# Summing squared keys over a head: fp32 products of 64x64 blocks, or a high and a low part with full 128x128 block-diagonal ones in float32r

**Trace summary.** The page is one execution under the profiler, slowest core; times in us unless marked ns, Lnnn a source line. Parts: engine busy times, 40 slices in busy tenths (PEclk is TensorE's granted clock), DMA queues, the critical chain, the costliest instruction groups (busy, mean ns, idle before and its releaser), DMA issues.

```text
span 2318.2 us, 49322 instructions
## 1 busy us (share of the span) xinstructions
PE 2304.5 (99%) x19374; PEld 2103.3 (91%) x19374; DVE 1535.3 (66%) x1974; ACT 1074.1 (46%) x1364; POOL 110.3 (5%) x142
## 2 busy tenths in 40 slices
PE   9999999999999999999999999999999999999998
PEld 9999999999999999998889999899888888888887
DVE  5678877748766666665444866648877877774444
ACT  5543344455444444443444556655444444444343
POOL 2000000012000000000000200012000000000000
PEclk9999999999999999999999999999999999999999
DMA  7554333465666666666665574465566665666664
GB/s 253 173 157 128 115 109 115 129 209 163 195 187 181 186 185 186 184 185 188 189 185 186 154 244 131 122 200 155 186 192 192 182 193 176 192 190 200 190 183 153
DMA packets 115833, 406.94 MB, mean 176 GB/s; under 512 B 13008, under 2 KB 17968, under 8 KB 115312
## 3 DMA queue, kind: packets, MB, share of 16 engines
q1 hardware_dynamic: 110672, 396.03, 55.9%
q10 hardware_dynamic: 5024, 8.87, 1.1%
HBM read 402.70 MB, written 2.15 MB: 175 GB/s over the span
## 4 chain that ended last, share of the span: by engine, by line
PE 96%; DVE 3%; issue 1%; ACT 1%; DMA 0%; DVEq 0%; ACTq 0%
PE ps L1878 25%; PE ps L1880 13%; PE ps L1882 8%; PE ps L1883 8%; PE ps L1884 8%; PE ps L2525 4%; PE ps L2523 4%; PE ps L2524 4%; PE ps L2069 3%; PE ps L2059 2%; PE ps L2060 2%; PE ps L2061 2%; PE ps L1842 2%; PE ps L1841 2%; PE ps L1840 2%; PE ps L2425 1%
## 5 line engine op out<-in xcount | busy, mean ns | idle before, releaser
L1038 DVE TENSOR_TENSOR wl<-raw,wh 128x1024 fp32r<-128x1024 f32 x743 | 907.5, 1233 | 655.7 <-ACT wh L576 654.1
L576 ACT ACTIVATE wh<-raw 128x1024 fp32r<-128x1024 f32 x743 | 777.1, 1057 | 888.9 <-PE ps L1880 361.5
L1878 PE MATMUL ps<-x,wh 128*128 128x512 f32 x1280 | 448.2, 393 | 0.8 <-DVE wl L1038 0.8
L1882 PE MATMUL ps<-xx,wh 128*128 128x258 f32 (+2 forms) x1336 | 380.6, 285 | 1.2 <-DVE xx L1071 0.8
L1883 PE MATMUL ps<-xx,wh 128*128 128x258 f32 (+2 forms) x1336 | 379.1, 284 | 0.0
L1884 PE MATMUL ps<-xx,wl 128*128 128x258 f32 (+2 forms) x1336 | 378.7, 283 | 0.0
L1880 PE MATMUL ps<-x,wl 128*128 128x256 f32 x1280 | 357.1, 279 | 0.0
L1878 PEld LDWEIGHTS ps<-x,wh 128*128 128x128 f32 x1280 | 239.8, 187 | 58.6 <-DVE wl L1038 1.1
L1882 PEld LDWEIGHTS ps<-xx,wh 128*128 128x128 f32 x1336 | 251.3, 188 | 3.5 <-DVE wl L1038 1.8
L1883 PEld LDWEIGHTS ps<-xx,wh 128*128 128x128 f32 x1336 | 251.3, 188 | 0.4
L1884 PEld LDWEIGHTS ps<-xx,wl 128*128 128x128 f32 x1336 | 251.4, 188 | 0.0
(11 more groups left out here) (347 smaller groups left out, 3846.7 us busy)
## 6 DMA issues: line engine op xcount, KB each, us to landing
raw<-in_gate_up SPq DMA_DIRECT2D x176, 512.0 KB, 3.7
raw<-in_down SPq DMA_DIRECT2D x176, 512.0 KB, 4.2
raw<-in_up SPq DMA_DIRECT2D x176, 512.0 KB, 4.1
raw<-in_w_in SPq DMA_DIRECT2D x103, 512.0 KB, 3.8
raw<-in_in SPq DMA_DIRECT2D x48, 512.0 KB, 3.7
raw<-in_w_out SPq DMA_DIRECT2D x32, 512.0 KB, 4.5
raw<-in_out SPq DMA_DIRECT2D x32, 512.0 KB, 3.7
bias<-bias_rows ACTq DMA_DIRECT2D x1, 4096.0 KB, 26.0
```

Source lines behind the costliest of these rows:

```text
L576: act.activation(wh[:, slot], raw[:, slot], ACT.Copy).then_inc(high_ready, 1)
L1038: dve.tensor_tensor(wl[:, slot], raw[:, slot], wh[:, slot].bitcast(F32), ALU.subtract).then_inc(low_ready, 1)
L1878: pe.matmul(ps[:, 4 * parity + m, :].rearrange("p (s n) -> p s n", s=2), w_high, hi, start=(k == 0), stop=False)
L1882: pe.matmul(out, w_high, hi, start=(k == 0), stop=False)
```

**Timings so far.**

| what | value |
|---|---|
| median of 3 runs | 2320.74 us (2319.3 to 2320.91) |
| the profiled execution: its own time | 2320.18 us |
| its span, first to last instruction | 2318.2 us |
| PE busy | 2304.5 us, 99% of the span |
| DVE busy | 1535.3 us, 66% |
| ACT busy | 1074.1 us, 46% |
| TensorE clock granted, mean | 0.999 of full |

**Reference program.**

```python
z = n @ w_in                                   # (272 x 6592), n is the normed input
...
k = zr[..., o1:o2]                             # (272 x 1024), after the token shift
...
kk = (k * k_k).astype(f32).reshape(hs)         # hs = (batch, 272, 16 heads, 64)
kk = kk / jnp.maximum(jnp.sqrt(jnp.sum(kk * kk, axis=-1, keepdims=True)), 1e-12)
k = k * (1.0 + (a - 1.0) * k_a)
```

**Change tried.** The squares are split as the weights are: ACT copies half of `rkr` (four feature tiles) into `sqh`, a float32r tile, and DVE writes the rest `sql = rkr - sqh`, also float32r. PE then forms, for each feature tile, two accumulating products with the full 128x128 block-diagonal ones, `bones_r`, which ACT copies once from `bones` to float32r. The two tiles serve both halves of the work one after the other. They lie where `fac` and part of `bk` lie, which are first written later.

ACT gets three copies: `bones_r` ahead of the square, the first `sqh` behind it, the second behind `lengths(0)`. DVE gets two subtractions, `length_squares_low(0)` between `lows(36, 1)` and `z_shift(3)`, and `length_squares_low(1)` between `low(40)` and `low(41)`. PE waits for each subtraction at the start of `head_lengths`; before it waited there for line 762 (`pre_act` 7), and for `lengths(0)` (`pre_act` 8) ahead of the second half, which stays.

```diff
+        sqh = region("sqh", [P, 4, L], 112160, F32R)
+        sql = region("sql", [P, 4, L], 116512, F32R)
+        bones_r = region("bones_r", [P, P], 120864, F32R)
...
+            act.wait_ge(consts, 16 * 6)
+            act.activation(bones_r[:], bones[:], ACT.Copy)
             act.activation(rkr[:], kn[:], ACT.Square).then_inc(pre_act, 1)
+            act.wait_ge(pre_act, 7)
+            act.activation(sqh[:], rkr[:, 0:4], ACT.Copy).then_inc(length_high, 1)
             highs(33, 3, 1)
             highs(36, 2)
             lengths(0)
+            act.activation(sqh[:], rkr[:, 4:8], ACT.Copy).then_inc(length_high, 1)
             highs(38, 3, 2)
             lengths(1)
...
+            def length_squares_low(half):
+                dve.wait_ge(length_high, half + 1)
+                dve.tensor_tensor(sql[:], rkr[:, TILE_HALF[half]], sqh[:].bitcast(F32), ALU.subtract).then_inc(length_low, 1)
...
             lows(36, 1)
+            length_squares_low(0)
             z_shift(3)
             lows(37, 2, 1)
             keys_by_rate()
-            lows(39, 5, 3)
+            lows(39, 2, 3)
+            length_squares_low(1)
+            lows(41, 3, 1)
...
             def head_lengths(half):
 
+                pe.wait_ge(length_low, half + 1)
                 for i in range(4):
-                    for rows in HEAD_ROWS:
-                        last = pe.matmul(ps[rows, 4 + i, 0:L], bones[rows, rows], rkr[rows, 4 * half + i, :], start=True, stop=True)
+                    pe.matmul(ps[:, 4 + i, 0:L], bones_r[:], sqh[:, i, :], start=True, stop=False)
+                    last = pe.matmul(ps[:, 4 + i, 0:L], bones_r[:], sql[:, i, :], start=False, stop=True)
                 last.then_inc(pre_pe, 1)
...
-            pe.wait_ge(pre_act, 7)
             head_lengths(0)
```

More of the change, by code:

```diff
@@ L321, in program @@
         pre_act, pre_dve, pre_pe = sem("pre_act"), sem("pre_dve"), sem("pre_pe")
+        length_high, length_low = sem("length_high"), sem("length_low")
         exp_ready, fac_ready, bk_ready, zeroed = sem("exp_ready"), sem("fac_ready"), sem("bk_ready"), sem("zeroed")
```

**Effect.** New time over old: 1.002, so close to no change.

The changed kernel takes 2324.72 us (median of 13 runs, 2323.92 to 2326.72), the kernel before 2319.96 us (13 runs, 2319.27 to 2321.36). That is 4.76 us or 0.205% slower; the ratio is 1.002 with a 95% interval of 1.0013 to 1.0027. It was forecast at 2324.2 us, range 2322.3 to 2327.2, and as no change by the bound of 0.2%, on which the measurement falls almost exactly. The time was right, in part by luck; one of the steps to it was not right: the clock did fall in the second wait.

A forecast was written before the change was run, and what follows sets the result against it. PE's matmul stream, busy 99% of the span, was taken as the bound. Net -0.27 us at the first head sum and +3.75 at the second made +3.48, so 2320.74 + 3.48 = 2324.2 us, range 2322.3 to 2327.2.

The forecast's parts named there:

- the second wait: PE stands 4.92 us at the second head sum for DVE's subtraction, queued behind keys_by_rate, low(39) and low(40); net +3.75 us.
- The gain of the products: At both head sums, eight ordinary float32r matmuls cost 1.00 us instead of 2.18 and 2.17; PE gains 2.35 us.
- ACT for nothing: ACT's added copies fit in its idle time ahead of high(34) and high(38), costing nothing; uncovered they would be 2.5 us.
- The first wait: PE stands 0.91 us at the first head sum for DVE's subtraction behind low(36); net of the cheaper products -0.27 us.
- With the clock held: The forecast's main case: PE's clock stays up through its waits, giving 2324.2 us; chance 0.56.
- rival 1: The clock falls while PE stands at the second head sum, costing 1.2 us (0.5 to 2.4): 2325.4 us; chance 0.36.
- its signs of being wrong: PE's second stand under 3 us, later PE waits shrinking by as much, or the clock low longer than at the start.
- They give nothing back: PE's remaining waits, at most 1.1 us each, lie behind work that moves along, so they recover none of the delay.
- Rivals 2 and 3: Waits hidden: 2318.4 us, chance 0.05; the 16 new products costing what the old blocks did: 2326.6 us, chance 0.03.
- Rival 2: DVE reaches the second subtraction before PE comes, so only the 2.35 us gain is left: 2318.4 us; chance 0.05.

**Why the prediction was right, and where it failed.**

- **The gain of the products, 2.35 us: right.** The local shift with both subtractions early is -2.3 us, and the old products under the new waits come to some 2.4 us more, once their shorter slow spell is counted. Full blocks alone bring 0.7 us of it; the format brings the rest.
- **ACT for nothing: right.** The three copies took 0.33, 1.11 and 1.11 us, and ACT still idled behind the first two together and behind the third.
- **The first wait, 0.91 us: right** (0.92). The subtraction takes 1.28 us and can't start before the end of `low(36)`, which hangs on PE's own chunk 32; placed earlier, it made no wait.
- **The second wait, 4.92 us: right** (4.96). The subtraction followed `keys_by_rate` and the pair of splits without a gap. Moving it ahead of them took the wait away, and the pair was then not late for PE either.
- **"With the clock held": failed.** The sum left the clock at 1.00 (chance 0.56) and put its fall into rival 1 (0.36). It fell in both profiles of the changed kernel, and in each of the four other kernels in which PE stood for 3.6 us or more. The row by which it weighed this, a fall more than 4 us after the last matmul, was no guide: here the clock fell after 2.4 to 5.0 us. Rival 1's price of 1.2 us was too small too, though its bounds of 0.5 to 2.4 held it: 2.07 us in the trace, and 2.0 to 2.4 by keeping PE busy. It came from the pace of the program's first matmuls, but the windows of the earlier trace rows show a granted clock of 1.00, so no row of before showed what matmuls cost at 0.50. PE worked at the lower clock for 4.4 us (136.01 to 140.45), longer than the slow pace at the start as the prediction read it (2.4 us and 0.4 ahead of it); a longer spell was one of its signs of being wrong. The ordinary steps went from 0.125 to 0.23 us. The Trainium skill's rule ("TensorE: Matmul & The Clock Gate", "HAM oscillation — how this bites in real kernels") that a long idle gap of PE is followed by slow matmuls agrees with these traces, and I gave it too little weight.
- **"They give nothing back": failed, in part.** The local shift is 5.7 us, the times differ by 4.76. In the traces the changed kernel regains 1.3 us between 288 and 369 us, where the kernel before idles 1.07 us, and some 0.4 us between 1287 and 1361 us, where a wait of 0.4 us of before is missing. The changed kernel and the eight edited ones come out 0.2 to 1.8 us under their local shift in whole time; part of that is scatter, since the median of before itself went from 2319.77 to 2320.74 us between sets of runs. It is not the new waits that are given back: the kernel with full float32 blocks has no wait at its head sums, has no wait of PE in its list from 340 to 420 us either, and comes out 0.9 us under its local shift too. What makes this idle time, and why the kernel before has more of it, was not settled. The missing 0.9 us is nearly half of what the clock cost, and the median of before is 0.78 us lower in 13 runs than in the 3 shown before. So the time came within 0.5 us of the forecast by luck, through errors of opposite sign, while the difference, 4.76 us, is 1.3 over the 3.48 forecast.
- **Rivals 2 and 3** did not happen. Rival 2 is what the version with both subtractions early does by design.

**What to carry to other kernels.**

Where one engine's stream fills the span, a cheaper operation whose operand another engine has to prepare is worth its saving only if that preparation stands early enough in the other engine's list; look at what is queued ahead of it, above all work that itself waits for the first engine's latest step. A long wait of TensorE costs its length and then a slow restart, here 3.6 to 7.5 us of wait and 1.6 to 2.7 us more, while the waits of 0.9 us left the clock at 1.00. So a few spare matmuls in the wait bring back the second part, and a better place in the list brings back both. Compare positions in the traces ahead of and behind the edit: a local shift shows tenths of a microsecond that whole times blur.

**What the runs showed of the hardware that was not expected.**

- The clock fell at different distances from the last matmul: 2.4 us in the changed kernel, and with two more subtractions 5.0 us (last matmul ended at 131.03, granted clock 1.00 until 136.0). In the kernel with one split less in the wait it fell after PE had already restarted. A wait of 3.6 us is thus neither safe nor sure to meet the fall before its end.
- At the lower clock an ordinary float32r step of 272 columns went from 0.125 to 0.23 us, and the 16 records of the old head sum from 2.05 to 3.89 us.
- Eight full float32 records of 272 columns cost 1.84 us in the stream and sixteen records of 64x64 blocks 2.18 us: the split into heads by block was nearly free, though not quite.
- The slow spell behind a wait had no fixed price: 1.6 us in the kernel with one split less in the wait, 1.7 with the old products under the new waits, 2.07 in the changed kernel and 2.7 in the kernel before with the wait alone. The shorter ones are those where the clock fell just as PE restarted.
